# Layer 0 of a conditioned decoder trunk: the U and K/V projections multiplied feature tile by feature tile while the modulation weights load, and the order and loads around them

**Trace summary.** The page is one execution under the profiler, slowest core; times in us unless marked ns, Lnnn a source line. Parts: engine busy times, 40 slices in busy tenths (PEclk is TensorE's granted clock), DMA queues, the critical chain, the costliest instruction groups (busy, mean ns, idle before and its releaser), DMA issues.

```text
span 667.8 us, 13165 instructions; the slowest of 8 cores (654.8 to 667.8 us)
## 1 busy us (share of the span) xinstructions
PE 597.7 (90%) x5526; PEld 551.2 (83%) x5526; DVE 398.3 (60%) x887; ACT 217.9 (33%) x463; POOL 15.1 (2%) x30
## 2 busy tenths in 40 slices
PE   0409999999999999879999979987999999989996
PEld 0209999988899999879999979986998889967773
DVE  1779946677867655688988868973255411231212
ACT  1418112223423000367676554412122321022212
POOL 0000001012000000000000010000000100000000
PEclk9957999999999999979999989997999999979998
DMA  7998999997699999927777999999999999999980
GB/s 198 314 335 318 327 302 339 315 311 251 225 302 338 340 326 324 351 53 247 270 268 243 236 335 339 335 316 340 345 336 344 311 343 328 342 291 327 332 318 17
DMA packets 36251, 197.56 MB, mean 296 GB/s; under 512 B 5088, under 2 KB 5728, under 8 KB 19296
## 3 DMA queue, kind: packets, MB, share of 16 engines
q1 hardware_dynamic: 35760, 196.16, 88.3%
q10 hardware_dynamic: 432, 0.55, 0.6%
HBM read 196.43 MB, written 0.26 MB: 295 GB/s over the span
## 4 chain that ended last, share of the span: by engine, by line
PE 76%; DMA 11%; DVE 5%; SPq 4%; issue 2%; ACT 1%; DVEq 0%; ACTq 0%
PE PS L721 39%; PE PS L701 11%; DMA ADA<-ada 6%; DMA WS<-weights 5%; PE PS L702 5%; SPq L562 3%; PE PS L739 3%; PE PS L755 3%; PE PS L647 3%; PE PS L845 2%; PE PS L844 2%; PE PS L846 2%; PE PS L674 2%; PE PS L857 2%; PE PS L658 1%
## 5 line engine op out<-in xcount | busy, mean ns | idle before, releaser
L721 PEld LDWEIGHTS PS<-HF,WS 128*64 128x64 f32 (+1 forms) x2164 | 183.6, 163 | 21.4 <-issue 17.8
L721 PE MATMUL PS<-HF,WS 128*64 128x66 f32 (+3 forms) x2164 | 192.9, 266 | 5.2 <-ACT HF L954 3.1
L1127 DVE CUSTOM_DVE_ANT_0 ADA<-ADA,COND 128x1024 f32<-128x1024 f32 x80 | 95.9, 1225 | 26.1 <-DMA ADA<-ada 26.0
L701 PE MATMUL PS<-H,WH 128*128 128x392 f32 x352 | 104.3, 367 | 4.1 <-DVE H L1186 4.1
L702 PE MATMUL PS<-H,WL 128*128 128x196 f32 x352 | 89.7, 255 | 0.0
L1115 DVE TENSOR_TENSOR WL<-WS,WH 128x2048 fp32r<-128x2048 f32 (+1 forms) x39 | 86.8, 2229 | 1.5 <-ACT WH L905 1.4
L905 ACT ACTIVATE WH<-WS 128x2048 fp32r<-128x2048 f32 (+1 forms) x39 | 72.3, 1867 | 40.6 <-DMA WS<-weights 39.3
L701 PEld LDWEIGHTS PS<-H,WH 128*128 128x128 f32 x352 | 67.2, 191 | 4.6 <-issue 4.6
L702 PEld LDWEIGHTS PS<-H,WL 128*128 128x128 f32 x352 | 68.4, 194 | 0.0
L701 PE MATMUL PS<-FF,WH 128*128 128x388 f32 x176 | 54.1, 377 | 6.3 <-issue 3.4
L1367 DVE SCALAR_TENSOR_TENSOR CV<-PS,COL,CV 128x194 f32<-128x194 f32 (+1 forms) x88 | 24.8, 345 | 51.0 <-ACT CV L997 51.0
(11 more groups left out here) (156 smaller groups left out, 720.2 us busy)
## 6 DMA issues: line engine op xcount, KB each, us to landing
WS<-weights SPq DMA_DIRECT2D x129, 1024.0 KB, 12.5
ADA<-ada SPq DMA_DIRECT2D x96, 512.0 KB, 12.7
WS<-weights SPq DMA_DIRECT2D x4, 768.0 KB, 14.4
LN<-ln SPq DMA_DIRECT2D x2, 1024.0 KB, 15.5
X<-x SPq DMA_DIRECT2D x1, 1296.0 KB, 17.4
MIXW<-mixw SPq DMA_DIRECT2D x2, 512.0 KB, 14.3
MIXB<-mixb SPq DMA_DIRECT2D x1, 784.0 KB, 11.8
CST<-consts SPq DMA_DIRECT2D x1, 768.0 KB, 28.4
```

The costliest lines, as they stand in the source:

```text
L701: mm(dst, WH[:, w, k, wc], x2, start=done + k == 0, stop=False)
L721: ins = mm(PS[p0:p0 + width, 2 * u.slot + j, 0:n], WS[w_slot[b]][:, k, c:c + width], src[:, done + k, c0:c0 + n], start=done + k == 0, sto ...
L1127: v.tensor_tensor_reduce(tile, tile, COND[:], 1.0, 0.0, ALU.mult, ALU.add, accum_out=ADA_SUM[:, n:n + 1]).then_inc(ada_sum, 1)
```

**Timings so far.**

| | before |
|---|---|
| time, median of 2 runs | 670.59 us (670.39 to 670.8) |
| the profiled execution: time, span of the slowest core | 669.6 us, 667.8 us |
| spans of the 8 cores | 654.8 to 667.8 us |
| TensorE busy | 597.7 us (90%), 5526 matmuls |
| VectorE busy | 398.3 us (60%) |
| ScalarE busy | 217.9 us (33%) |
| DMA | 197.56 MB, mean 296 GB/s |
| chain that ended last | PE 76%, DMA 11%, DVE 5% |

**Reference program.**

```python
def rms_norm(x, w):
    return x * rsqrt(mean(x * x) + 1e-6) * w

# x (1, 512, 1024), c (1, 1024), DEPTH = 2, all float32
c_act = silu(c)
for l in range(DEPTH):
    mod = c_act @ ada_w[l] + ada_b[l]                       # 1024 -> 6 * 1024
    sh1, sc1, g1, sh2, sc2, g2 = split(mod, 6)
    h = rms_norm(x, norm1_w[l]) * (1 + sc1) + sh1
    q, k, v, z, gates = split(h @ w_in[l], ...)             # 1024, 128, 128, 2 * 1024, 2 * 1024
    q, k = rope(q), rope(k)
    y_attn = sliding_window_attention(q, k, v, sinks[l])    # window 128, 16 heads, 2 kv heads
    u, v2 = split(gelu(z), 2)
    y_sgu = u * mix(layer_norm(v2))                         # per chunk of 128 rows, 8 groups
    gate_a, gate_b = split(sigmoid(gates), 2)
    x = x + g1 * ((gate_a * (y_sgu @ proj_a[l]) + gate_b * (y_attn @ proj_b[l])) @ w_out[l])
    h2 = rms_norm(x, norm2_w[l]) * (1 + sc2) + sh2
    x = x + g2 * ((silu(conv3(h2 @ w_gate[l])) * (h2 @ w_up[l])) @ w_down[l])
out = rms_norm(x, final_norm_w)
```

**Change tried.** The 16 tiles of SC1 and SH1 go through the ADA ring, in pairs, one tile of each for feature tile k = 0 to 7. x is loaded first, in two halves, and the weights of U come as four blocks of two feature tiles by 1024 columns each ("UK"), between the pairs, as does the block of KV. For each k, VectorE makes two dots, the scale and the shift of that tile and the scaled tile; ScalarE adds the shift, and TensorE multiplies tile k with all 8 column tiles of U (8 matmuls) and then tile k - 1 with K and V (6 matmuls). U takes four banks, two column tiles to a bank. After this comes ZV, then Q, with the LayerNorm of ZV's result in VectorE's part of Q, then pairs of MIX and GA. The first attention step of layer 0 moves from Q's third block to the first MIX. The other 80 dots are spread anew: none with Q, more with ZV, GA and PB. The diff, cut to its core:

```diff
@@ -103,9 +103,10 @@
 
 
 HALVED = (("KV", "ZV", "G", "UP", "D"), ())
-ADA_DOTS = {"ZV": (2, 3, 3, 3), "U": (1,) * 4, "Q": (1,) * 4, "GA": (3,) * 4, "GB": (3,) * 4, "PA": (3, 2, 3, 2),
-            "PB": (1, 2, 1, 2), "O": (1,) * 4, "UP": (0, 1) * 5 + (0,)}
+ADA_DOTS = {"ZV": (3, 3, 3, 4), "GA": (4, 3, 4, 3), "GB": (3,) * 4, "PA": (3,) * 4,
+            "PB": (2,) * 4, "O": (2, 1, 1, 0), "UP": (0, 1) * 5 + (0,)}
 ADA_DOTS_DOWN = (2, 1, 1)
+STARTED = ("KV", "U")
 
 
 class User:
...
@@ -135,8 +137,19 @@
             for _ in range(dots):
                 tiles.append(len(blocks) - 1 + LO_AHEAD)
         users.append(User(kind, l, i, mine))
-        if parts:
+        if parts and kind != "START":
             add_sums(l)
+
+    def add_started():
+
+        add("START", 0, 0)
+        for m in range(DT // 2):
+            blocks.append((0, "UK", m, DT))
+        blocks.append((0, "KV", 0, DT))
+        users[-1].blocks = list(range(len(blocks)))
+        users.append(User("KV", 0, 0, [DT // 2]))
+        for i in range(4):
+            users.append(User("U", 0, i, [DT // 2 - 1]))
 
     def add_sums(l):
 
...
@@ -181,18 +194,24 @@
 
 
     for l in range(DEPTH):
-        start = next(n for n, u in enumerate(users) if u.l == l and u.kind == "Q" and u.i == 2)
+        start = next(n for n, u in enumerate(users) if (u.l, u.kind, u.i) == ((0, "MIX", 0), (1, "Q", 2))[l])
         end = next(n for n, u in enumerate(users) if u.l == l and u.kind == "PB")
         places, steps = [u for u in users[start:end] if u.kind != "ADA"], UNITS[l] + 3
         for w in range(steps):
             places[w * len(places) // steps].steps.append(w)
+    for u in users:
+        u.root = (u.l, u.kind, u.i) in ((0, "ZV", 3), (1, "U", 0))
+        first = {(0, "Q"): 0, (1, "U"): 1}.get((u.l, u.kind))
+        if first is not None and 0 <= u.i - first < len(KEY_ROWS[u.l]):
+            u.ln = u.i - first
     counts = {}
     used, last_use = [0] * 4, [-4, -3, -2, -1]
     spans = []
     for l in range(DEPTH):
         mine = [p for p, u in enumerate(users) if u.l == l and u.steps]
         after = next(p for p, u in enumerate(users) if u.l == l and u.kind == "PB")
-        spans.append(range(mine[0] - 1, max(mine[-1] + 1, after)))
+        first = max(p for p in range(mine[0]) if users[p].kind != "ADA")
+        spans.append(range(first, max(mine[-1] + 1, after)))
     for p, u in enumerate(users):
 
         last_ffn = u.l == DEPTH - 1 and u.kind in ("G", "UP", "ROWS")
...
@@ -204,8 +223,9 @@
             u.slot = DOWN_SLOT
             u.nth = used[u.slot]
             used[u.slot] += 1
-        elif u.kind not in ("NORM", "ADA", "FIN"):
-            u.slot = min(slots, key=lambda n: last_use[n])
+        elif u.kind not in ("NORM", "ADA", "FIN", "START"):
+            fixed = {"RMS": 3, "KV": 2, "U": u.i % 2}
+            u.slot = fixed[u.kind] if started(u) or p == 0 else min(slots, key=lambda n: last_use[n])
             u.nth, u.prev = used[u.slot], last_use[u.slot]
             u.upper = used[2:]
             used[u.slot] += 1
...
@@ -253,7 +278,12 @@
 
 def parts_ahead(u, ahead):
 
-    return [b + ahead for b in u.blocks] if u is not None else []
+    if u is None or u.kind == "START":
+        return []
+    if started(u):
+        n = 0 if u.kind == "KV" else u.i + 1
+        return [DT // 2 + 1 + n] if n < ahead else []
+    return [b + ahead for b in u.blocks]
 
 
...
@@ -555,16 +590,44 @@
 
         @block.sync
         def _(sp):
+            def load_tile(q):
+
+                if q >= ADA_RING:
+                    sp.wait_ge(ada_sum, q - ADA_RING + 1)
+                sp.dma_start(ADA[:, q % ADA_RING], ada0[first_dots[q]] if q < FIRST else ada[q - FIRST]).then_inc(ada_loaded[q % ADA_RING], 16)
+
+            def load_pair(k):
+                load_tile(2 * k)
+                load_tile(2 * k + 1)
+
+            def load_block(b):
+                kt = blocks[b][3]
+                sp.dma_start(WS[w_slot[b]][:, 0:kt], weights[offsets[b]:offsets[b + 1]]
+                             .rearrange("(p k n) -> p k n", p=P, k=kt)).then_inc(w_loaded[w_slot[b]], 16)
+
+            for h in range(2):
+                k = slice(h * DT // 2, (h + 1) * DT // 2)
+                sp.dma_start(X[:, k], x[:, k]).then_inc(x_in[h], 16)
             sp.dma_start(COND[:], cond.to_broadcast([P, D])).then_inc(cond_in, 16)
-            for n, j in enumerate(first_dots):
-                if n == DT // 2:
-                    sp.dma_start(X[:], x).then_inc(x_in, 16)
-                sp.dma_start(ADA0[:, j, :], ada0[j]).then_inc(ada0_in[j], 16)
+            load_pair(0)
+            load_block(0)
+            load_pair(1)
+            load_block(DT // 2)
+            load_pair(2)
+            load_block(1)
+            load_pair(3)
+            load_pair(4)
+            load_block(2)
+            load_pair(5)
+            load_pair(6)
+            load_block(3)
+            load_pair(7)
             for b, (l, kind, i, kt) in enumerate(blocks):
-                if (l, kind, i) == (0, "U", 0):
-                    sp.wait_ge(mod_ready, ADA_FIRST)
+                if b <= DT // 2:
+                    continue
+                if (l, kind, i) == (0, "ZV", 2):
                     sp.dma_start(LN[0][:], ln[0:1].to_broadcast([P, 2, SGU])).then_inc(ln_in, 16)
-                if (l, kind, i) == (0, "Q", 0):
+                if (l, kind, i) == (0, "Q", 1):
                     sp.dma_start(MIXB[0][:], mixb[0:1, :, 0:NM[0]].to_broadcast([P, GROUPS, NM[0]])).then_inc(mix_in, 16)
                     sp.dma_start(MIXW[:], mixw[0]).then_inc(mix_in, 16)
                 if (l, kind, i, b) == (0, "D", 0, first_b[0, "D", 0]):
...
@@ -771,15 +830,57 @@
                         ins = mm(PS[h * OWN:(h + 1) * OWN, 2 * u.slot + 1, c], gate, IDENT, start=True, stop=True)
                 ins.then_inc(aux_done, 1)
 
+            def start_u(k):
+
+                pe.wait_ge(h_plain, k + 1)
+                w = WS[w_slot[k // 2]][:].rearrange("p k n -> p (k n)")
+                if k % 2 == 0:
+                    wait_loaded(pe, k // 2)
+                for i in range(4):
+                    for a in range(2):
+                        c = k % 2 * SGU + (2 * i + a) * P
+                        ins = mm(result(user("U", 0, i))[:, a], w[:, c:c + P], HF[0][:, k], start=k == 0 and a == 0,
+                                 stop=k == DT - 1 and a == 1)
+                if k % 2:
+                    ins.then_inc(w_done, 1)
+
+            def start_kv(k):
+
+                u = user("KV", 0, 0)
+                b, n = u.blocks[0], NI[0]
+                w = piece(b)
+                pe.wait_ge(h_ready, k + 1)
+                if k == 0:
+                    pe.wait_ge(w_hi, pieces.index(b) + 1)
+                    wait_lo(pe, b)
+                for j in range(2):
+                    wc = slice(j * P, (j + 1) * P)
+                    dst = PS[:, 2 * u.slot + j, 0:n]
+                    mm(dst, WH[:, w, k, wc], H[:, k, 0, :], start=k == 0, stop=False)
+                    mm(dst, WH[:, w, k, wc], H[:, k, 1, :], start=False, stop=False)
+                    ins = mm(dst, WL[w_slot[b]][:, k, wc], H[:, k, 0, :], start=False, stop=k == DT - 1)
+                if k == DT - 1:
+                    ins.then_inc(w_done, 1)
+
             def never(k):
                 pass
 
-            pe.wait_ge(const_in, 16)
             pe.wait_ge(ones_set, 1)
             before = None
             for u in users:
                 l, i, s = u.l, u.i, u.slot
-                if u.kind in ("NORM", "ADA"):
+                if u.kind in ("NORM", "ADA") or started(u):
+                    continue
+                if u.kind == "START":
+                    pe.wait_ge(const_in, 16)
+                    for k in range(DT):
+                        start_u(k)
+                        if 0 < k < DT - 1:
+                            start_kv(k - 1)
+                        if k == DT - 2:
+                            start_kv(k)
+                    start_kv(DT - 1)
+                    before = user("KV", 0, 0)
                     continue
...
@@ -811,25 +912,6 @@
                     mm(PS[:, 2 * s, 0:n], ONES[:], SQ[:, 1, 0:n], start=False, stop=True).then_inc(aux_done, 1)
                 elif u.kind == "KV" and not halved(l, "KV"):
                     plain(u, HF[l], 0, NI[l], lambda k: pe.wait_ge(h_plain, DT * l + k + 1), before)
-                elif u.kind == "KV":
-                    b = u.blocks[0]
-                    w, n = piece(b), NI[l]
-                    pe.wait_ge(w_hi, pieces.index(b) + 1)
-                    for k in range(DT):
-                        pe.wait_ge(h_ready, k + 1)
-                        for j in range(2):
-                            wc = slice(j * P, (j + 1) * P)
-                            dst = PS[:, 2 * s + j, 0:n]
-                            mm(dst, WH[:, w, k, wc], H[:, k, 0, :], start=k == 0, stop=False)
```

(160 more changed lines are left out.)

46 lines of the change are left out of this document (19 added, 27 removed).

**After the run.** New time over old: 1.0244, so slower.

| | before | after |
|---|---|---|
| time, median | 670.5 us | 685.2 us |
| the profiled execution: time, span of the slowest core | 669.6 us, 667.8 us | 689.1 us, 687.3 us |
| spans of the 8 cores | 654.8 to 667.8 us | 671.0 to 687.3 us |
| TensorE busy | 597.7 us (90%) | 614.1 us (89%) |
| VectorE busy | 398.3 us (60%) | 400.8 us (58%) |

The ratio is 1.0244, 95% interval 1.0215 to 1.0272: the change made the kernel slower by 2.4%, 15 us.

The account below looks back on a forecast made before the run. The prediction took the load stream to bound the kernel first where the change acts, TensorE afterwards. Its sum was 670.6 - 16 (net lead) + 2 (gaps) = 656.6, about 656 us, range 649 to 666.

Parts of the forecast that it names:

- 2 us for gaps: During the gates: moved dots and attention steps, now in 16 places, load VectorE more; 2 us added to the time.
- the start: Up to ZV: loads done at about 57 us, then dots and multiplies; ZV starts at about 66 us instead of 61.3.
- the 16 forecast: Net lead: U's 21.3 us of gapless TensorE time goes, less 5 us for ZV's later start; 16 us earlier.
- does the stream keep up?: Loads after the start: 5.3 MB needed earlier; 11 us of idle DMA time from 150 to 200 us takes most.
- The strongest way to the other side: TensorE at half clock in the start, 10 us late; no stream slack for the gates costs as much again: 674 us.

**Why the prediction was wrong.**

**The outcome and its cause.** 656 us were forecast and 685.2 measured (before: 670.5). The main cause is where the change starts layer 0's attention. Moved from Q's third block to the first mixing, its 19 steps are dealt over 16 weight blocks and mixings ("places") instead of 18, and GA's and GB's third blocks hold two. There TensorE waits for probabilities that VectorE scales only after 3 or 4 modulation dots of 1.15 us. In the changed kernel that is 11.2 us of standing still on every core, and 1.7 us more at the second mixing. Two runs show it from both sides: this move alone, put on the kernel before, took 685.6 us beside 667.9 (ratio 1.025, 1.0206 to 1.0294), and with the move alone taken out of the changed kernel the median span of the cores at an undisturbed clock fell from 679.9 to 661.4 us, level with the 661.5 of the kernel before, with the wait down to 0.5 us. The time of its slowest core did not follow: 682.2 and, run again, 679.6 us beside 667.9 and 667.2, with pairs of cores at a mean clock of 0.88 to 0.94. Why these came with this kernel each time is open.

**The step that failed first: "2 us for gaps".** The prediction saw that the attention steps move into 16 places and charged 2 us for VectorE's load. It treated the move as a share of busy time. VectorE was busy for 7.7 of 10 us from 150 to 200 us before, and for 8.0 in the ten us of the changed kernel that hold the first stop; what changed is which instruction stands ahead of which. VectorE takes its work in order, so a scaling that is ready waits behind dots that nobody needs soon. In the changed kernel the dots run from 162.15 to 166.7 us, the scaling follows at 166.83, the transposes at 167.44. (The Trainium skill, page "Perfetto Trace Analysis", section "Tensor Engine Instruction (MATMUL, LD_WEIGHTS)", says that ScalarE, VectorE and GpSimd are strictly first in, first out; this trace agrees.) Placing the scaling ahead of the dots, with nothing else changed, cut that wait from 12.9 to 1.7 us and the median span from 679.9 to 670.2. In the rest, a doubled place also makes TensorE wait for ScalarE's copy between its two transposes, 2.7 us each; no run shows what that alone costs. The term was sized at 2 us and measured at 15.5 (alone) to 18.5 (undone).

**A part of that term: the clock.** Each stop costs more than its length. Over the ten us that hold most of the stop of 6.2 us the granted clock read 0.69 and over the next ten 0.79, a mix of the two levels, 2.4 and 1.2 GHz; a group of 20 matmul records took 5.94 us there instead of 3.51, and 5.47 after the stop of 5.0 us. So the two stops carried another 4.4 us in these two groups alone. (The Trainium skill, page "TensorE: Matmul & The Clock Gate", Part 1, gives 1.2 GHz for an array that has been idle; what TensorE did ahead of these slow groups was to stand still, as it says.) The prediction looked for the half clock in the start, where it turned out harmless: the granted clock was 0.50 from 20 to 30 us and 0.96 to 1.00 from then to 110, with U and K/V fed tile by tile.

**The step that held: the start.** ZV was to begin at about 66 us and began at 66.6 on core 0. The mixing began at 127.4 instead of 141.0 us, 13.6 us of the 16 forecast; Q took some 5 us longer than its 21.3 us of multiplies. VectorE, busy for 9.7 of 10 us there, did ZV's last statistics and the LayerNorm after a wait for a modulation tile that ended at 110 us.

**The second step that failed: "does the stream keep up?"** The prediction argued that 5.3 MB are needed earlier and that 11 us of idle DMA time between 150 and 200 us would give most of them (at 330 GB/s they give 3.6 MB). With the attention start put back, the kernel shows what the new start is worth alone: on the undisturbed cores, nothing. Their median span is 661.4 us, before 661.5; their lead is 8.6 us at the start of PA and 1.6 us at the end of O. The idle DMA time did not fill up. From 120 to 200 us it was 12 to 16 us on these cores and 7 to 14 before; on core 0 it moved ahead, from 140 to 190 us to 130 to 170. One queue issues all loads in order; the six-tile ring fills while Q has no dots, the next tile waits for a dot, and the weights wait behind the tile: on core 0 three tiles took 16.9 us to issue from 125.15 us on, and the next weight block was issued at 142.09. From 170 to 280 us the DMA engines were then full, and at O TensorE stopped for 3.5 to 5.3 us, for a product that VectorE makes behind dots whose tiles came late. That it is bytes was shown by loading only half of each of the 63 tiles up to O, with all dots and waits kept: the stop went, O ended 13 us earlier, 6 of them gained ahead of the mixing and 7 between PA and the end of O, and the median span fell from 661.6 to 648.0 us. Giving Q its dots back made the hole smaller but won nothing: span 663.8 us, with TensorE waiting 2 to 5 us longer in Q for VectorE's rotation. So the prediction took idle time of an average stretch for spare time that the stream could use, without asking what made it idle. How much of the lead a better order of the loads, or the product ahead of the dots, could keep was not tried.

**The strongest way to the other side** was named as half clock in the start and no slack for the gates, 674 us. The outcome did fall on that side, but not by that way: the start was not late, the missing slack of the stream cost the lead and no more, and the loss came from the order on VectorE.

**What to carry to other kernels.**

When a change moves where a software pipeline begins, work out again which place gets two steps, and look at what the second step needs from an in-order engine in that same place; a share of busy time does not show it. Put work that nobody waits for, such as the modulation dots, behind work that the busiest engine waits for. Idle DMA time counts as room for an earlier start only when it is known why the queue stood still: with a ring that compute frees, loads stop when the compute that frees it stops, and bytes not loaded then are missing later.

**What the runs showed of the hardware that I had not expected.**

Behind each of four stops of TensorE of 5.0 to 6.2 us, in two kernels, 20 float32 matmul records took 5.31 to 5.94 us instead of 3.51, about another 0.4 of the stop's own length in that one group. Feeding TensorE by pieces, busy for 7.3 to 8.0 of 10 us between 30 and 60 us, left its clock at 0.96 to 1.00, with waits of up to 2.7 us for a tile.
